# Table products, weight slots and the order of steps in a one-layer hybrid decoder kernel on eight cores

## The chip, the cores and the metric

The kernel runs on all 8 cores of one Trainium2 chip (trn2) as one program. The cores exchange nothing; each computes its share from its own copy of the inputs. The metric is the device time of the slowest core in microseconds, and the figure given for the kernel is the median of its timed executions.

## What is computed

One layer with two groups of heads reads one normalised input (adaLN modulation of RMSNorm); D_MODEL is 1024, the prompt has 1024 tokens, and there are 8 sample sequences of 8 new tokens with 4096 cached positions each:

```python
shift, scale, gate = split(silu(c) @ w_ada + b_ada)
h = rms_norm(x, norm_w) * (1 + scale) + shift
qa, fa, ia, ga, za, qb, kb, vb, zb = split(h @ w_in)          # nine sections of 512
# group A (HGRN2, 4 heads): forget gate f = lb + (1-lb) * sigmoid(fa), k = (1-lb) * sigmoid(-fa), v = ia
#   recurrent state over all positions, o_a = rms_norm(o * sigmoid(ga)) * silu(za)
# group B (differential attention, 4 heads): q, k normalised per half of 64, T5 bias table of 32 buckets,
#   softmax(q1 k1) - lam * softmax(q2 k2), times v; rms_norm; * silu(zb)
y = x + gate * (concat(o_a, o_b) @ w_out)
```

Outputs are y, the new k and v, and the recurrent states, for the prompt and for the samples.

## The kernel before

Core c owns 128 prompt tokens and one sample sequence (136 columns together, "own"); the other 896 prompt positions are "x_first" (512) and "x_second" (384). A core computes the sections QB, KB, ZB, QA, GA and ZA for its own 136 columns only ("own" units, plain fp32), V and K of group B and the forget gate and value of group A for all positions it needs ("tok", "pre" and "all" units). For these, weights and h are each split into a high part in fp32r and a rest, and each product is three matmuls (Wh hT-high, Wh hT-low, Wl hT-high; lines 1496 to 1498 and 1504 to 1506).

**Prologue.** `for l in range(N_ADA)` on TensorE (from line 1397) takes 16 blocks of w_ada, 512 KB each, in pairs: behind an odd l four column groups are multiplied (L1404, eight matmuls in the trace) and `wa_used` rises by 2. The blocks land in `raw`, a ring of RAW = 4 slots; SyncE's `load(l)` waits until the block four before has been used (lines 557 to 566), and SyncE's queue also brings par, constants, x_own, the four parts of x_first and, behind l = 5, the one-hot table (rel, buckets). In between TensorE makes the sum of squares of the own columns (l = 4, L1412), that of x_first (l = 11, L1416), and five products of the bias table, 512 columns each (l = 9, 11, 13, L1425). Product c >= 3 uses a bank again and waits until ScalarE has copied product c - 3 (`tab_ok`); ScalarE makes these copies (`copy_table`, L782) behind all its squares of x_first. Behind L1416 come ScalarE's root (`rsqrt`, L750 and L751), eight VectorE products (L1057), the copy of the modulation (L1060), its transposes (L1431) and then the units.

**Units and steps.** `plan()` writes 92 units in order; `schedule()` hangs every other step behind a unit: `put(u, (step, n))` appends it behind unit u, and each engine runs through the one list STEPS and executes its own part of each step, in that order. A step waits on semaphores of the others. Units alternate over three PSUM banks, so unit i waits until unit i - 3 has been read. A split of weight block r (ScalarE copy L813, VectorE difference L1114) is put behind the last unit that uses the block four before, ahead of the steps put by hand.

Steps that the change and the prediction touch, with their places before:

- `xb_sq`, `xb_sum` (behind units 5 to 7): squares of x_second and their sum; for k = 7 TensorE's part of `xb_sum` adds the partitions (L1532, behind unit 7). `xb_rs` (behind unit 8) is the root.
- `qk_sq(1)`, `qk_sum(1)`, `qk_norm(1)` (behind units 10, 11 and 12): norm of the own keys; `qk_sum` is L1526 on TensorE.
- `h_val`, `h_hi`, `h_lo` 16 to 23 (behind units 9 to 12): modulated x_second and its two parts (VectorE L1093 and L1105, ScalarE L831).
- `turn_keys(c)` (VectorE, two transposes, L1195), `score(c)` (TensorE, L1560, waits for both and for `add_bias(c - 2)`), `add_bias(c)` (VectorE, L1182): nine chunks of cached keys, behind units 11, 13, ..., 20. GpSimd gathers keys (L657) as the transposes free slots.
- `vx_sum(0)` (behind unit 14) and `vx_sum(1)` (behind unit 60): ScalarE copies and VectorE sums (L1120, three operations) the new tokens' values; the first waits for GpSimd's clearing of the pads, the second for `vx_mm(15)`.
- forget gate, head b: units 48 + 3b to 50 + 3b ("all"), then `f_scan(b)` (ScalarE Ln L948, VectorE scans L1303 to L1305, ScalarE Exp L951, VectorE product L1308), then `f_turn(b)` on TensorE (L1677, waits for `kd_ok`).
- behind unit 50, in this order: `split(12)`, `b_sum`, `b_out`, `f_scan(0)`, `gate_mm(1)`. `b_out` is ScalarE's root, which sets `brs_ok`. Behind unit 51 follow `gate_mm(2)` and `vx_mm(12)` on TensorE (L1609, L1520).
- `ends` (behind unit 60; VectorE L1317 to L1321, ScalarE L959 to L962), `lev_d(0)` (behind unit 61; L1338, then two Exp), and behind unit 62 `f_turn(3)` and `ends_turn` (TensorE L1684, then L1688).

Two more waits of TensorE inside these steps, the first in `vx_mm(12)` (index 4), the second in `ends_turn` between the four turns of L1684 and the four of L1688, where 4 means that both parts of `vx_sum(1)` are done:

```python
            if VX.index(r) == 4:
                pe.wait_ge(s["brs_ok"], 1)
...
            ins.then_inc(s["end_t"], 1)
            pe.wait_ge(s["vx_ok"], 4)
```

## Time and profile before

| | us |
|---|---|
| median of 3 executions (421.01 to 427.64) | 424.39 |
| time of the profiled execution | 416.49 |
| its span on the slowest core, core 0 | 414.7 |
| spans of the eight cores | 402.4 to 414.7 |
| TensorE matmul busy | 360.9 (87%) |
| TensorE weight load busy | 309.5 (75%) |
| VectorE busy | 176.0 (42%) |
| ScalarE busy | 141.8 (34%) |
| GpSimd busy | 54.2 (13%) |
| DMA moved | 66.70 MB, mean 161 GB/s |

"Idle before, releaser" in a timeline is the time that an engine stood idle ahead of the instruction, and the instruction or transfer that ended it. The granted clock (PEclk) is that of TensorE: 1.00 is 2.4 GHz and 0.50 is 1.2 GHz. A matmul's end is modelled, so neighbouring rows can overlap by some 0.1 us. L followed by a number is a line of the kernel.

### The profile page before, as it was taken

The page shows a single profiled execution, that of the slowest core. Times are in us where ns is not written, and L with a number is a line of the kernel's source. Part 1 is how long each engine was busy: PE and PEld are TensorE (multiplying, and loading weights), DVE is VectorE, ACT ScalarE, POOL GpSimd, SP SyncE. Part 2 cuts the span into 40 slices and gives each one's busy share as a digit, 9 for nine tenths or more (in the row PEclk, how much of TensorE's full clock was granted, in tenths as well). Part 3 has the DMA queues.
Part 4 walks back from the last instruction along what each step waited for, and adds up shares of the span by engine and source line. Part 5 has one row for each costly group of instructions (what it writes and reads, how often), then busy time and mean ns, then how long its engine had stood idle before and what let it go on. Part 6 is the DMA issues. An engine that isn't in the chain of part 4 may idle for free.

```text
span 414.7 us, 7593 instructions; the slowest of 8 cores (402.4 to 414.7 us)
## 1 busy us (share of the span) xinstructions
PE 360.9 (87%) x3192; PEld 309.5 (75%) x3192; DVE 176.0 (42%) x416; ACT 141.8 (34%) x271; POOL 54.2 (13%) x67
## 2 busy tenths in 40 slices
PE   1064879779979899999999999998999879999996
PEld 0030268678868798887679889987889769999995
DVE  0123468577886512152376240045533864221014
ACT  2221335534410223241643332464575452111110
POOL 0000000731431408610133000000000000000001
PEclk9995559689999999999999999999999969999999
DMA  6997789999355638781326567315231000030163
GB/s 147 245 264 267 226 298 291 314 274 337 113 196 155 213 145 290 225 307 70 104 62 201 171 203 198 108 52 201 91 128 38 2 2 2 3 131 2 39 200 120
DMA packets 21842, 66.70 MB, mean 161 GB/s; under 512 B 4576, under 2 KB 5794, under 8 KB 21808
## 3 DMA queue, kind: packets, MB, share of 16 engines
q1 hardware_dynamic: 15344, 45.03, 34.7%
q0 software_dynamic: 5824, 21.04, 15.4%
q8 instruction: 25, 0.41, 0.4%
q10 hardware_dynamic: 640, 0.15, 0.2%
q14 instruction: 9, 0.07, 0.1%
HBM read 63.48 MB, written 2.72 MB: 160 GB/s over the span
## 4 chain that ended last, share of the span: by engine, by line
PE 68%; DMA 10%; DVE 9%; ACT 5%; issue 4%; SPq 2%; DVEq 0%; ACTq 0%; PEldq 0%
DMA raw<-w_ada 8%; PE proj L1478 7%; PE proj L1504 7%; PE proj L1496 7%; PE proj L1505 6%; PE proj L1506 6%; PE proj L1497 6%; PE proj L1498 6%; PE proj L1448 3%; DMA raw<-w_in 3%; PE work L1560 2%; PE work L1404 2%; PE work L1595 2%; PE work L1736 2%; PE work L1659 1%
## 5 line engine op out<-in xcount | busy, mean ns | idle before, releaser
L1496 PE MATMUL proj<-Wh,hT 128*128 128x256 f32 x256 | 76.5, 299 | 0.0
L1497 PE MATMUL proj<-Wl,hT 128*128 128x256 f32 x256 | 72.7, 284 | 0.3 <-issue 0.3
L1498 PE MATMUL proj<-Wh,hT 128*128 128x256 f32 x256 | 72.6, 283 | 0.0
L1478 PE MATMUL proj<-hO,raw 128*128 128x136 f32 x384 | 53.8, 302 | 5.0 <-DMA raw<-w_in 3.6
L1478 PEld LDWEIGHTS proj<-hO,raw 128*128 128x128 f32 x384 | 51.2, 209 | 8.2 <-issue 7.5
L1504 PE MATMUL proj<-hT,Wh 128*128 128x344 f32 (+2 forms) x160 | 56.2, 351 | 0.0
L1505 PE MATMUL proj<-hT,Wh 128*128 128x344 f32 (+2 forms) x160 | 54.2, 339 | 0.1
L1506 PE MATMUL proj<-hT,Wl 128*128 128x344 f32 (+2 forms) x160 | 54.0, 338 | 0.0
L1496 PEld LDWEIGHTS proj<-Wh,hT 128*128 128x128 f32 x256 | 49.1, 192 | 3.1 <-issue 2.5
L1497 PEld LDWEIGHTS proj<-Wl,hT 128*128 128x128 f32 x256 | 49.2, 192 | 1.1 <-issue 1.0
L1498 PEld LDWEIGHTS proj<-Wh,hT 128*128 128x128 f32 x256 | 49.0, 192 | 0.0
L1404 PE MATMUL work<-raw,small 128*32 128x512 f32 x64 | 14.3, 980 | 28.3 <-DMA raw<-w_ada 28.3
L858 ACT ACTIVATE region<-proj 128x256 f32<-128x256 f32 x32 | 12.2, 380 | 74.3 <-PE proj L1498 61.9
L1504 PEld LDWEIGHTS proj<-hT,Wh 128*128 128x128 f32 x160 | 30.0, 188 | 6.2 <-issue 4.6
L1506 PEld LDWEIGHTS proj<-hT,Wl 128*128 128x128 f32 x160 | 30.1, 188 | 1.6 <-issue 0.3
L1505 PEld LDWEIGHTS proj<-hT,Wh 128*128 128x128 f32 x160 | 30.1, 188 | 1.4
L1114 DVE TENSOR_TENSOR Wl<-raw,Wh 128x1024 fp32r<-128x1024 f32 x13 | 15.7, 1223 | 33.6 <-ACT Wh L813 31.5
L1404 PEld LDWEIGHTS work<-raw,small 128*32 128x32 f32 x64 | 1.7, 132 | 36.0 <-issue 24.7
L730 POOL DMA_DIRECT2D sp<-region x1 | 0.6, 574 | 183.0 <-DVE region L1381 183.0
L1195 DVE STREAM_TRANSPOSE region<-region 128x1024 uint32<-128x1024 uint32 x16 | 18.9, 1222 | 8.1 <-PE work L1560 8.1
L657 POOL DMA_INDIRECT region<-cache_k,idx x16 | 15.7, 982 | 29.9 <-DVE region L1195 23.7
L744 ACT ACT_TABLE_LOAD x10 | 12.8, 1283 | 18.5 <-PE work L1677 7.0
(240 smaller groups left out, 530.6 us busy)
## 6 DMA issues: line engine op xcount, KB each, us to landing
raw<-w_in SPq DMA_DIRECT2D x37, 512.0 KB, 4.9
raw<-w_ada SPq DMA_DIRECT2D x24, 512.0 KB, 5.9
raw<-w_out SPq DMA_DIRECT2D x8, 384.0 KB, 3.7
region<-x_first SPq DMA_DIRECT2D x4, 512.0 KB, 15.3
region<-up_scratch POOLq DMA_DIRECT2D x4, 448.0 KB
region<-w_in SPq DMA_DIRECT2D x3, 512.0 KB, 6.0
region<-x_second SPq DMA_DIRECT2D x4, 384.0 KB, 8.7
raw<-w_out SPq DMA_DIRECT2D x2, 512.0 KB, 4.6
```

Source lines behind the costliest of these rows:

```text
L657: pool.indirect_dma_start(out=key_slot(n), out_offset=None, in_=cache_k, in_offset=bass.IndirectOffsetOnAxis(ap=idx_k[:, n:n + 1], axis=0) ...
L744: nc.scalar.preload_act_table_set(name)
L1114: tt(Wl[:, r % WS, :], weights_in(r)[0], Wh[:, r % WS, :].bitcast(F32), ALU.subtract).then_inc(s["split_ok"], 1)
L1195: nc.vector.transpose(KTs[:, (n % 2) * 2 * SEC:(n % 2 + 1) * 2 * SEC].bitcast(U32), key_slot(n).bitcast(U32)).then_inc(s["transposed"], 1)
L1404: ins = mm(W[32 * c:32 * c + 32, 2, :], silu_c[:, k, :], raw[:, (l - 1 + c // 2) % RAW, (c % 2) * SEC:(c % 2 + 1) * SEC], start=(k == 0), ...
L1478: ins = mm(bank[:, 0:OS], w[:, k * P:(k + 1) * P], hO[:, k, :], start=(k == 0), stop=(k == KT_N - 1))
L1496: mm(out, hT[:, k, 0, tok], wh, start=(k == 0), stop=False)
L1497: mm(out, hT[:, k, 0, tok], wl, start=False, stop=False)
L1498: ins = mm(out, hT[:, k, 1, tok], wh, start=False, stop=(k == KT_N - 1))
L1504: mm(bank[:, 0:c1 - c0], wh, hT[:, k, 0, c0:c1], start=(k == 0), stop=False)
L1505: mm(bank[:, 0:c1 - c0], wh, hT[:, k, 1, c0:c1], start=False, stop=False)
L1506: ins = mm(bank[:, 0:c1 - c0], wl, hT[:, k, 0, c0:c1], start=False, stop=(k == KT_N - 1))
```

## The change

The ring for the blocks of w_ada has six slots: four in `raw` and two in parts of `region` that hold nothing yet. Later loads use the four of `raw` as before. SyncE's order of the first transfers changes: the one-hot table goes behind l = 3, x_first's second and third parts go behind l = 4 and l = 5. TensorE's table products stand behind l = 5 (four of them) and l = 7 (one). The last sum of x_second becomes a step of its own, `xb_mm`, behind unit 8. `qk_sq(1)` goes ahead of the pieces 19 and 20, `qk_sum(1)` behind unit 12. `add_bias(c - 1)` goes ahead of `turn_keys(c + 1)`. `vx_sum(0)` goes behind unit 15, `vx_sum(1)` behind unit 62, ahead of `ends_turn`. `f_scan(b)` goes directly behind its last unit, ahead of the split and of the steps put by hand. The functions' arithmetic is unchanged.

```diff
--- before.py
+++ after.py
@@ -78,7 +78,7 @@
 R_N = 60
 SMALL = 906
 
-RAW = 4
+RAW, ARING = 4, 6
 WS = 4
 KVR, VR, KEYS = 3, 5, 5
 
@@ -206,16 +206,15 @@
     put(kb + 2, ("split", 3), ("qk_sum", 0))
     put(kb + 2, ("vx_mm", 2))
     put(kb + 4, ("vx_mm", 3))
-    put(va + 2, ("vx_sum", 0))
     for k in range(KT_N):
         put(kb + 1 + k // 3, ("xb_sq", k), ("xb_sum", k))
     put(kb + 3, ("qk_norm", 0))
-    put(kb + 4, ("xb_rs", 0), ("turn_keys", 0))
+    put(kb + 4, ("xb_mm", 0), ("xb_rs", 0), ("turn_keys", 0))
     pieces(kb + 5, 16, 19, c)
+    put(kb + 6, ("qk_sq", 1))
     pieces(kb + 6, 19, 21, c)
-    put(kb + 6, ("qk_sq", 1))
-    put(kb + 7, ("qk_sum", 1))
     pieces(kb + 7, 21, 22, c)
+    put(va, ("qk_sum", 1))
     pieces(va, 22, 24, c)
     put(va, ("qk_norm", 1))
     put(va + 2, ("h_split", 0))
@@ -223,9 +222,10 @@
     for c in range(NCH + 1):
         u = score_at[c]
         put(u, ("score", c))
-        put(u, ("turn_keys", c + 1))
         if c:
             put(u, ("add_bias", c - 1))
+        put(u, ("turn_keys", c + 1))
+    put(va + 3, ("vx_sum", 0))
     put(score_at[NCH], ("add_bias", NCH), ("s_max", 0))
     put(k0, ("s_turn", 0), ("s_turn", 1))
     put(k0 + 1, ("s_value", 0), ("s_value", 1), ("s_turn", 2), ("s_turn", 3))
@@ -258,14 +258,13 @@
     put(f0 + 1, ("b_sq", 0))
     put(f0 + 2, ("b_sum", 0), ("b_out", 0))
     for h in range(H):
-        put(f0 + 3 * h + 2, ("f_scan", h))
         put(f0 + 3 * h + 4 + h // 3, ("f_turn", h))
     for k in range(KT_N):
         put(f0 + 1 + k, ("gate_mm", k))
     put(f0 + KT_N + 1, ("gate_mod", 0))
     put(f0 + KT_N + 3, ("gate_turn", 0))
-    put(i0, ("vx_sum", 1))
     put(i0, ("ends", 0))
+    put(i0 + 2, ("vx_sum", 1))
     put(i0 + 2, ("ends_turn", 0))
     for n in range(len(LEVELS)):
         put(i0 + 1 + n, ("lev_d", n))
@@ -287,6 +286,8 @@
     steps += [("h_own", 0)] + after.pop(-1)
     for i, unit in enumerate(UNITS):
         steps.append(("unit", i))
+        if unit[0] == "all" and unit[3] == 2:
+            steps.append(("f_scan", unit[2]))
         while split < len(HEAVY) and LAST[split - WS] <= i:
             steps.append(("split", split))
             if HEAVY[split][0] == IA:
@@ -418,6 +419,8 @@
     assert at_keys + NTAB <= xb_at and xb_at + KT_N * XB <= RW - KT_N * XA
     sqa = [flat(KV[:, 1 + j // 2])[:, XA * (j % 2):XA * (j % 2 + 1)] for j in range(SQA)]
     direct = [flat(KV[:, j]) for j in range(DIRECT)]
+    spare = [region[:, 6 * H * OS:6 * H * OS + DM], region[:, at_q + 16 * 32:at_q + 16 * 32 + DM]]
+    assert 6 * H * OS + DM <= at_b and at_q + 16 * 32 + DM <= at_keys
 
 
     KTn = region[:, 0:2 * PRE].rearrange("p (i n) -> p i n", i=2)
@@ -496,12 +499,28 @@
     N_OWN = index_among(F0, "own")
     own_raw = {QB: qN, KB: kO, ZB: zB, QA: qA, GA: gA, ZA: zA}
 
+    def ada_loads(n):
+
+        return len(range(n, N_ADA, ARING))
+
     def slot(load):
-        return raw_in[load % RAW], 16 * (load // RAW + 1)
+        if load < N_ADA:
+            n = load % ARING
+            return raw_in[n] if n < RAW else direct_in[n - RAW], 16 * (load // ARING + 1)
+        return raw_in[load % RAW], 16 * ((load - N_ADA) // RAW + 1 + ada_loads(load % RAW))
+
+    def direct_full(r):
+
+        return 16 * (1 + (ada_loads(RAW + r) if RAW + r < ARING else 0))
+
+    def ada_slot(load):
+
+        n = load % ARING
+        return raw[:, n, :] if n < RAW else spare[n - RAW]
 
     def weights_in(r):
 
-        return (direct[r], direct_in[r], 16) if r < DIRECT else (raw[:, load_of("split", r) % RAW, :], *slot(load_of("split", r)))
+        return (direct[r], direct_in[r], direct_full(r)) if r < DIRECT else (raw[:, load_of("split", r) % RAW, :], *slot(load_of("split", r)))
 
     def vx_bank(n):
 
@@ -554,16 +573,17 @@
 
         def load(l):
 
-            if l >= RAW:
-                was, n = LOADS[l - RAW]
+            ring = ARING if l < N_ADA else RAW
+            if l >= ring:
+                was, n = LOADS[l - ring]
                 if was == "split" and n in VX:
                     sp.wait_ge(s["vx_used"], VX.index(n) + 1)
                 sp.wait_ge(*{"ada": (s["wa_used"], n + 1), "gate_mm": (s["gate_used"], n + 1), "split": (s["split_ok"], n + 1),
                              "unit": (s["proj_done"], n + 1)}[was])
-            to = raw[:, l % RAW, :]
+            to = ada_slot(l) if l < N_ADA else raw[:, l % RAW, :]
             what, n = LOADS[l]
             if what == "ada":
-                sp.dma_start(to, w_ada[n // 2, :, (n % 2) * DM:(n % 2 + 1) * DM]).then_inc(raw_in[l % RAW], 16)
+                sp.dma_start(to, w_ada[n // 2, :, (n % 2) * DM:(n % 2 + 1) * DM]).then_inc(slot(l)[0], 16)
             elif what == "gate_mm":
                 sp.dma_start(to, w_ada[n, :, 2 * DM:3 * DM]).then_inc(raw_in[l % RAW], 16)
             elif what == "split":
@@ -582,10 +602,10 @@
             if l == 1:
                 sp.dma_start(cst[:, 0:C_BLK], a["constants"][:, 0:C_BLK]).then_inc(cst_in, 16)
                 sp.dma_start(hO[:, :, :], a["x_own"]).then_inc(xo_in, 16)
-            if l in (2, 3, 4, 6):
-                k = {2: 0, 3: 2, 4: 4, 6: 6}[l]
+            if l in (2, 4, 5, 6):
+                k = {2: 0, 4: 2, 5: 4, 6: 6}[l]
                 sp.dma_start(xA[:, k:k + 2, :], a["x_first"][:, k:k + 2, :]).then_inc(xa_in[k // 2], 16)
-            if l == 5:
+            if l == 3:
                 for g in range(2):
                     rows = slice(64 * g, 64 * g + 33)
                     sp.dma_start(rel[rows, :], a["rel"]).then_inc(hot_in, 16)
@@ -1402,7 +1422,7 @@
 
                 for c in range(4):
                     ins = mm(W[32 * c:32 * c + 32, 2, :], silu_c[:, k, :],
-                             raw[:, (l - 1 + c // 2) % RAW, (c % 2) * SEC:(c % 2 + 1) * SEC],
+                             ada_slot(l - 1 + c // 2)[:, (c % 2) * SEC:(c % 2 + 1) * SEC],
                              start=(k == 0), stop=(k == KT_N - 1))
                 ins.then_inc(s["wa_used"], 2)
             if l == 4:
@@ -1414,10 +1434,10 @@
             if l == 11:
                 pe.wait_ge(s["sq_added"], KT_N - 1)
                 mm(W[:, 1, :], ones, sqa[0], start=True, stop=True).then_inc(s["sq_used"], 1)
-            if l in (9, 11, 13):
+            if l in (5, 7):
 
                 pe.wait_ge(hot_in, 64)
-                for c in range(l - 9, min(l - 7, TCH)):
+                for c in range(4) if l == 5 else range(4, TCH):
                     w = min(512, NTAB - 512 * c)
                     if c >= 3:
                         pe.wait_ge(s["tab_ok"], c - 2)
@@ -1526,10 +1546,9 @@
                 ins = mm(to[:, j, :], left, pairs(of)[:, j, :], start=True, stop=True)
             ins.then_inc(done, 1)
 
-        def xb_sum(k):
-            if k == KT_N - 1:
-                pe.wait_ge(s["sq_added"], 2 * (KT_N - 1))
-                mm(W[:, 0, 0:XB], ones, sqb[0], start=True, stop=True).then_inc(s["sq_used"], 1)
+        def xb_mm(_):
+            pe.wait_ge(s["sq_added"], 2 * (KT_N - 1))
+            mm(W[:, 0, 0:XB], ones, sqb[0], start=True, stop=True).then_inc(s["sq_used"], 1)
 
         def qk_sum(j):
             pe.wait_ge(cst_in, 32)
@@ -1763,7 +1782,7 @@
                 ins = mm(W[:, 1, hs], KDs[0:QS, h, :], vx[0:QS, hs], start=True, stop=True)
             ins.then_inc(s["ds_done"], 1)
 
-        part = {f.__name__: f for f in (unit, xb_sum, vx_mm, qk_sum, score, s_turn, s_value, s_sel, gate_mm, gate_turn, key_sum,
+        part = {f.__name__: f for f in (unit, xb_mm, vx_mm, qk_sum, score, s_turn, s_value, s_sel, gate_mm, gate_turn, key_sum,
                                         a_score, a_turn, a_value, b_sum, f_turn, ends_turn, lev_p, diag, s_start, o,
                                         o_sum, state)}
         for step, n in STEPS:
```

## Rows read from the trace of the kernel before

**Rows 1.** TensorE, DMA and others in the chain that ended last: shares of the span.

```profile
PE 68%; DMA 10%; DVE 9%; ACT 5%; issue 4%; SPq 2%; DVEq 0%; ACTq 0%; PEldq 0%
```

**Rows 2.** Timeline of TensorE, 38 to 54 us: start, length, instruction, [idle before <- releaser].

```profile
38.18 1.93 PE L1404 MATMUL work<-raw,small 128*32 128x512 f32 x8 [0.58 <-DMA raw<-w_ada]
40.04 1.13 PE L1425 MATMUL proj<-region 33*128 33x512 f32 x4
42.62 1.24 PE L1404 MATMUL work<-raw,small 128*32 128x512 f32 x8 [1.45 <-DMA raw<-w_ada]
43.79 2.08 PE L1416 MATMUL work<-region,cst 128*128 128x512 f32 x2
...
53.58 1.11 PE L1431 MATMUL work<-cst,region 128*128 128x128 f32 x4 [0.91 <-DVE region L1060]
```

**Rows 3.** Windows: stretch, length, TensorE busy (matmuls), PEclk, DMA share, GB/s.

```profile
28.00:32.00 4.00, 1.48 (x8) 0.72 1.00 262
36.00:40.00 4.00, 3.42 (x16) 0.50 0.41 113
75.67:80.92 5.25, 5.25 (x20) 0.50 0.94 316
87.73:91.15 3.42, 3.42 (x17) 0.50 0.99 297
334.62:340.30 5.68, 5.68 (x27) 0.50 0.01 3
```

**Rows 4.** Timeline of VectorE in the prologue.

```profile
47.28 4.91 DVE L1057 TENSOR_TENSOR region<-region 128x512 f32<-128x512 f32 x8 [10.85 <-ACT region L751]
```

**Rows 5.** Timeline of TensorE on core 1, 40 to 50 us.

```profile
49.00 0.97 PE L1431 MATMUL work<-cst,region 128*128 128x128 f32 x4 [2.73 <-DVE region L1060]
```

**Rows 6.** Timeline of TensorE, 84 to 122 us.

```profile
86.97 0.92 PE L1532 MATMUL work<-region,cst 128*128 128x384 f32 x2 [2.14 <-DVE region L1011]
...
119.83 1.08 PE L1560 MATMUL work<-region 128*32 128x128 f32 x32 [2.49 <-DVE small L1182]
```

**Rows 7.** Timeline of VectorE, 95 to 116 us.

```profile
95.96 0.62 DVE L1105 SCALAR_TENSOR_TENSOR hT<-region,small,hT 128x384 fp32r<-128x384 f32 x1 [0.75 <-issue]
...
102.83 2.37 DVE L1195 STREAM_TRANSPOSE region<-region 128x1024 uint32<-128x1024 uint32 x2 [2.02 <-PE work L1560]
...
113.54 2.13 DVE L1120 TENSOR_TENSOR region<-work,region 8x512 f32<-8x512 f32 x3 [0.45 <-ACT region L874]
```

**Rows 8.** Timeline of TensorE, 279 to 336 us.

```profile
279.55 0.62 PE L1520 MATMUL work<-raw,small 128*8 128x128 f32 x16
...
285.64 0.98 PE L1677 MATMUL work<-cst,region 128*128 128x128 f32 x7 [1.49 <-DVE region L1308]
...
334.62 1.11 PE L1684 MATMUL work<-cst,region 128*128 128x128 f32 x4 [4.53 <-DVE region L1321]
```

**Rows 9.** Chain that ended last, 273 to 287 us: start, length, what.

```profile
274.55 0.94 ACT Wh L813
275.51 1.28 ACT L744
...
278.24 0.73 DVE region L1291
```

**Rows 10.** Timeline of ScalarE, 322 to 337 us.

```profile
322.93 1.25 ACT L948 ACTIVATE region<-region,small 128x1032 f32<-128x1032 f32 x1
326.72 0.95 ACT L951 ACTIVATE region<-region 128x896 f32<-128x896 f32 x1 [2.54 <-DVE region L1305]
...
336.31 0.59 ACT L955 ACTIVATE region<-work 128x512 f32<-128x512 f32 x1
```

**Rows 11.** Timeline of VectorE, 328 to 336 us.

```profile
328.91 2.13 DVE L1120 TENSOR_TENSOR region<-work,region 8x512 f32<-8x512 f32 x3
...
334.48 0.89 DVE L1338 TENSOR_TENSOR region<-region 128x128 f32<-128x128 f32 x4
```

**Rows 12.** Chain that ended last, 335 to 337 us.

```profile
335.74 0.85 PE work L1688 x4
```

## The prediction

> **What bounds the kernel now.** I read the chain that ended last first: 68% of the span is TensorE's matmuls, 10% DMA, 9% VectorE, 5% ScalarE [rows 1]. So the end is moved by time in which TensorE waits, by time in which its clock is at the lower of its two levels (1.2 instead of 2.4 GHz), or by removed matmuls; the change removes no matmul. I then went through TensorE's timeline and listed every idle stretch over 0.25 us. After the first own-token unit starts at 56.1 us they add up to 18.2 us; before it TensorE mostly waits for w_ada. Three places belong to the change.
>
> Place 1, the prologue. TensorE waits for pairs of modulation blocks [rows 2]. Only four slots exist, so while TensorE waits for a pair the queue has nothing further to bring: in 36 to 40 us the DMA engines are busy to 0.41, against 1.00 in 28 to 32 us [rows 3]. The sum of squares L1416 starts only after the sixth block (l=10, 11) and ends at 45.87; from there ScalarE's root takes 1.41 us and eight VectorE products 4.91 us [rows 4], 52.19 in all, then the copy of mod and L1431 at 53.58. Two things finish almost together on this core: VectorE at 52.19 and the last modulation product at 52.68. On core 1 VectorE alone is last: TensorE waits 2.73 us for its copy [rows 5]. So what counts is when L1416 ends, 6.98 us ahead of L1431 at the least (0.73 more on this core).
>
> Place 2, units 7 to 17 (84 to 128 us). TensorE waits 2.14 us for VectorE's second sum of squares, and 2.49 us ahead of the scores at 119.83 [rows 6]. After the first of these the clock is at 0.50 for 3.42 us [rows 3], 1.7 us lost. In between VectorE is the tight engine, but it waits itself: 0.75 us, 2.02 us (turn_keys(1) needs score(0), which stands behind qk_sum(1)), and 0.45 us followed by 2.13 us of vx_sum(0) [rows 7].
>
> Place 3, the forget-gate stage. TensorE waits 1.49 us ahead of f_turn(0) and 4.53 us ahead of ends_turn [rows 8].
>
> **The change part by part, and its cost.**
>
> *Six slots, table products earlier.* Nothing is added or removed: 16 loads of 512 KB, five table products, the same bytes in front of each block but for the order of the one-hot table and two parts of x. Loads l=10, 11 no longer wait for l=6, 7. The empty 0.59 of the stretch 36 to 40 us is 2.4 us; the sixth pair can land that much sooner, so TensorE starts it at 40.2 instead of 42.62. It is free then: the fifth pair is done when today's table products start, at 40.04 [rows 2], and these are gone from there. Moved ahead, product c=3 waits for a table copy that ScalarE makes after all squares of x's first part; that holds the fourth pair by some 0.8 us, inside the 2.4. On this core the spare 0.73 us comes on top, as the last product then ends about 50. Bounds: at most the wait of 1.45 us ahead of the sixth pair, the 1.13 of table products ahead of it, 1.04 if L1416 runs at the full clock (half of its 2.08) [rows 2] and the spare, 4.4 in all; at least about 0.5 (third rival). I take **-2.5**, near the measured empty stretch. POOL's queue gets its table earlier, but there it waits for x_second; SP gets ahead at the start, and its later loads follow units.
>
> *xb_mm behind unit 8.* The sums are ready at 86.97, a unit of own tokens is 2 us at the full clock, so unit 8 covers the wait: 2.14 and the 1.7 of lower clock go from TensorE. But its next need is VectorE's chain (h_val, h_lo, turn_keys), which starts at 94.1 whatever TensorE does, as qk_norm(0) and turn_keys(0) fill VectorE until then. So this gain is not added; it lets score(0) be early.
>
> *qk_sq(1), qk_sum(1), add_bias ahead of turn_keys, vx_sum(0) a unit later.* Score(0) no longer stands behind qk_sum(1). On VectorE up to score(3), 0.75 + 2.02 + 0.45 + 2.13 = 5.35 us go [rows 7]. Of this about 0.35 comes back, because turn_keys(3) now waits for score(2) itself. Score(3) comes 5.0 us earlier than 119.83. vx_sum(0) falls behind turn_keys(4), where VectorE waited 1.54 us for TensorE, and add_bias, 0.6 us each, now runs while TensorE scores: enough to keep the 5.0 up to score(8). POOL's key gathers wait for the transposes, which come earlier too, so they shift along. TensorE now stands up to 2.8 us ahead of score(2), where it stood 0.61. Bounds: -6.5 if the small waits up to score(8) go too, -3 if that new wait brings the lower clock for one such stretch (1.7). I take **-5.0**.
>
> *f_scan ahead of the split.* For f_scan(0) this has a victim. vx_mm(12), behind unit 51, waits for brs_ok, ScalarE's root in b_out(0). Today ScalarE goes: split copy 0.94, table load, root, ready at 278.24 [rows 9], and vx_mm(12) runs unhindered at 279.55 [rows 8]. After the change it goes from 274.55: table load 1.28; Ln of f_scan, VectorE's scans and Exp, 4.73 us together (322.93 to 327.66, the same steps of f_scan(3)) [rows 10]; split copy 0.94; root 1.45 (from 276.79, where the load ends, to 278.24). With some 0.05 between steps that is 283.0. TensorE waits 3.4 us, does unit 52 (4.0 us) and reaches f_turn(0) at 287.6 instead of 285.64: **+2.0**, the 1.49 us that f_scan(0) saves already counted. Queued behind that wait are unit 52 and, through f_turn(0), ScalarE's next sigmoids. For heads 1 and 2 TensorE has no wait at f_turn, so there is nothing to gain. A pause of that length also costs clock. Of the pauses seen, those of 3.60 us at 72.1 and 4.53 us at 330.1 were followed by 5.25 and 5.68 us of matmuls at 0.50, the one of 2.14 us by 3.42 us [rows 3]; half of each is lost, 1.7 to 2.8. I take **+2.0** more, with 0 and 3.4 as ends.
>
> *vx_sum(1) two units later.* Ahead of `ends` VectorE saves 2.13 us [rows 11]; moving f_scan(3) ahead of split(15) saves ScalarE's 0.94 but puts VectorE's 1.2 us of the same split on the path. So ends_turn's first four turns start at 332.8 instead of 334.62. But the second four wait for vx_ok=4, that is for vx_sum(1), and this now stands behind lev_d(0) and f_turn(3): VectorE's lev_d(0) ends at 333.55 (0.89 after 332.7), ScalarE's two exponentials, unit copy and f_turn copy take 1.5 (from 335.37, where lev_d(0) ends today, to 336.9 [rows 10, 11]), its vx copy 0.5, VectorE's three sums 2.1: 337.8. Today they start at 335.74 [rows 12]. **+2.1**, with TensorE waiting 1.9 us less in front and 4 us in between. From there to the end TensorE has no idle stretch that could absorb it. The clock is at its lower level here before and after; ends +1.5 and +3.5.
>
> **Sum:** -2.5 -5.0 +2.0 +2.0 +2.1 = **-1.4 us**. The profiled execution has a span of 414.7 and a time of 416.49; this gives 415.1, a ratio of 0.997. The median shown, 424.39, lies 1.9% above the profiled execution, and I assume that the same holds after: **423.0 us**.
>
> **A rule against the trace.** The DMA engines moved 262 GB/s in 28 to 32 us at a busy share of 1.00 [rows 3], although they had work queued all the time. The Trainium skill (HBM Reference, its opening table and the note on the shared domain) says that two cores share one memory domain of about 716 GB/s and get about 358 each. The trace stays below that share in most full stretches, which agrees with shared memory as the limit.
>
> **The rivals.**
>
> 1. *The first half pays more, and the new pauses leave the clock up* (0.24). Prologue -4, place 2 -6, pauses +2.0 and +2.1, nothing for the clock: -5.9, 418.4 us. For it: on core 1 and others the pause of 2.49 us at the scores also brought the lower clock, which would go. Against it: the two long pauses on this core brought the lower level, and the new one is nearly as long.
>
> 2. *The pause ahead of vx_mm(12) decides, and the kernel gets slower* (0.16). The clock falls for twice the short stretch (6.8 us, -3.4 lost), so that mechanism costs 5.4. With place 2 at -3.5 (clock lost there once) and the prologue at -2: -5.5 +5.4 +2.1 = +2.0, 426.4 us. It decides from the point where the first half gives less than this pause and the one in ends_turn cost, 7.5. The Trainium skill (TensorE: Matmul & The Clock Gate, "HAM oscillation — how this bites in real kernels") warns that waits of TensorE between bursts bring it back to half rate; the trace agrees, with 0.50 behind each of the three pauses named above.
>
> 3. *Memory sets the prologue, not slots* (0.12). If the sixth pair comes at 262 GB/s, its 1.05 MB need 4.0 us after 38.18 and land at 42.2, against 42.62. The prologue then gives 0.5 and the sum is +0.6, 425.0 us. All eight cores fill the gap at the same time, which speaks for it; the 316 GB/s of the stretch at 75.67 us [rows 3] speaks against it. [...]
>
> My forecast (net -4 to +1) has 0.48.
>
> **The numbers.** Predicted 423.0. All best ends together (-4.4, -6.5, +2.0, 0, +1.5) give -7.4 us, 417.0; all worst ends (-0.5, -3.0, +2.0, +3.4, +3.5) give +5.4, 429.8. The range 416.0 to 427.5 holds the three rivals and the best corner, with one microsecond for the spread of a median whose runs reach from 421.0 to 427.6, and leaves out the worst corner, where several bad ends would have to meet. A measurement of this kernel can tell about 2% (8.5 us) from no change: faster by that needs all best ends and more, 0.09; slower by that is beyond the sum of the worst ends, 0.03; the rest 0.88.
>
> **What the profile after would show.** L1416 ends near 43.5, L1431 starts near 51, no DMA stretch near 0.4 ahead of it. No wait at xb_mm; the wait ahead of score(2) grows to 2 to 3 us and the one ahead of score(3) is below 0.5. TensorE waits some 3.4 us ahead of L1520 behind unit 51, for ScalarE's L751, and f_turn(0) follows unit 52 without a wait. The wait ahead of L1684 falls to 2.7 us, and a new one of 4 us, for VectorE's L1120, stands ahead of L1688. The forecast is wrong if either of the two new waits is missing, if key gathers land too late for the earlier transposes, or if the prologue keeps its length.

## The result

The changed kernel ran in 430.75 us (median of 22 executions, 419.93 to 439.02), the kernel before in 419.62 (22 executions beside them). The ratio is 1.0091 [1.0063, 1.0119]: about 3.8 us slower, clear of noise and well under the 2% (8.5 us) of the prediction. I had forecast 423.0 against 424.39, a ratio of 0.997. In some executions the four cores of one die show a lower granted clock than the others and take longer; the ratios leave such executions out, the core means below such dies, and the medians neither, which is why the two medians lie further apart than the ratio.

The ratio goes by the slowest core. In the six executions behind it the slowest core's span lies 8.3 us above the mean of the eight, against 5.0 to 5.9 in the three larger sets of executions of the kernel before. What widened the distance is not shown. By core means the loss is smaller, 1.1 to 2.5 us (412.1 against 409.6 to 411.0).

In the profiled execution of the changed kernel cores 0 and 1 have mean clocks of 0.894 and 0.889, the others 0.947 to 0.958, so I read cores 2 to 7, and core 4 in the rows. From line 550 on, lines have moved by 19 or 20 against before: L1404 is L1424, L1416 is L1436, L1425 is L1445, L1431 is L1451, L1520 is L1540, L1560 is L1579, L1609 is L1628, L1684 and L1688 are L1703 and L1707. In the kernels tried below they differ by one or two from these.

Timeline of TensorE in the profile after, core 4: start, length, instruction, [idle before <- releaser].

```profile
29.62 1.63 PE L1445 MATMUL proj<-region 33*128 33x512 f32 x2 [3.62 <-ACT region L802]
...
35.82 1.58 PE L1424 MATMUL work<-region,small 128*32 128x512 f32 x8
37.34 1.12 PE L1436 MATMUL work<-region,cst 128*128 128x512 f32 x2
...
41.47 1.06 PE L1424 MATMUL work<-raw,small 128*32 128x512 f32 x8 [1.83 <-DMA raw<-w_ada]
45.45 1.11 PE L1451 MATMUL work<-cst,region 128*128 128x128 f32 x4 [2.91 <-DVE region L1080]
...
100.99 1.24 PE L1579 MATMUL work<-region 128*32 128x128 f32 x32 [3.02 <-DVE region L1215]
...
267.53 0.62 PE L1540 MATMUL work<-raw,small 128*8 128x128 f32 x16 [3.26 <-ACT region L771]
...
295.36 0.64 PE L1628 MATMUL work<-raw,small 128*32 128x256 f32 x8 [1.54 <-DMA raw<-w_ada]
...
321.88 0.66 PE L1703 MATMUL work<-cst,region 128*128 128x128 f32 x4 [2.57 <-DVE region L1341]
326.83 1.01 PE L1707 MATMUL work<-cst,region 128*8 128x128 f32 x4 [4.29 <-DVE region L1140]
```

Read against [rows 2, 6, 8]: the wait of 2.14 us at the sum of x_second (xb_mm) and the 1.49 us ahead of f_turn(0) are gone, the 4.53 us ahead of `ends_turn` has become 2.57. In exchange there are four new ones: 3.62 us ahead of the fourth table product, 3.02 ahead of score(2), 3.26 ahead of vx_mm(12), 4.29 between the two halves of `ends_turn`; and a fifth, 1.54 us ahead of gate_mm(7), that I had not thought of. The last one waits for a load from w_ada.

Windows of the profile after, core 4, behind three of these: stretch, length, busy time and instructions of PE, PEld, DVE, ACT and POOL, PEclk, DMA share, GB/s.

```profile
101.50:104.90 3.40, 3.40 (x37) 3.05 (x26) 3.40 (x8) 0.00 (x0) 2.36 (x2) 0.54 0.48 154
268.80:272.20 3.40, 3.40 (x15) 3.40 (x14) 0.58 (x2) 0.00 (x0) 0.00 (x0) 0.53 0.89 320
323.40:330.20 6.80, 3.37 (x16) 3.12 (x17) 4.21 (x10) 1.82 (x5) 0.00 (x0) 0.52 0.01 2
```

TensorE has no idle time in the first two, at a clock of 0.54 and 0.53: each lost some 1.7 us to the lower of the two clock levels.

To put numbers on the stages I took the start of the first unit as zero on each core and compared the medians over cores (eight before, cores 2 to 7 after) of when TensorE starts a step. After minus before, in us:

| step | shift | what it shows |
|---|---|---|
| score(3) | -3.45 | middle stage |
| gate_mm(0) | -4.45 | middle stage, complete |
| f_turn(0) | -0.61 | +3.84 for the wait at vx_mm(12) and the clock behind it |
| f_turn(3) | +1.18 | +1.8, most of it gate_mm(7): -0.67 ahead of it at f_turn(1), +0.92 at it |
| second half of ends_turn | +3.25 | +2.07 for vx_sum(1) |
| end | +3.2 | |

In this pair of executions the first unit itself starts 1.5 us earlier by the same medians, but on the latest core at 56.6 us against 56.1 before. One pair does not carry far, and the kernels tried below share one prologue or the other. With the old prologue (five traces) the median core starts its first unit at 53.4 to 53.7 us and the latest at 55.0 to 57.9; with the changed one (nine traces) at 52.0 to 53.1 and 54.5 to 56.6. So the changed prologue is worth about 0.8 us, and about 1 on the latest core. The middle stage scatters too: from the first unit to gate_mm(0) the mean over the cores without a lowered clock is 206.2 us after and 210.2 before, but 206.6 to 209.8 in the six other traces with the changed middle stage and prologue, and 210.2 to 212.4 in the six traces with the old middle stage. Over all of them the middle stage gives 3.6 us and not 4.45.

### The profile page after: what moved, and what is told of

Read it like the earlier page. It is cut to its first block, busy times and chain, and to the rows that moved or that the text cites. A ratio compares the mean times of both kernels' runs of the same rounds, so it can differ in the third digit from the quotient of the medians.

```text
span 427.7 us, 7593 instructions; the slowest of 8 cores (404.6 to 427.7 us)
## 1 busy us (share of the span) xinstructions
PE 376.8 (88%) x3192; PEld 324.9 (76%) x3192; DVE 173.9 (41%) x416; ACT 142.2 (33%) x271; POOL 54.1 (13%) x67
## 4 chain that ended last, share of the span: by engine, by line
PE 72%; DVE 9%; DMA 8%; ACT 6%; SPq 3%; issue 2%; DVEq 0%; ACTq 0%
PE proj L1498 9%; PE proj L1516 7%; PE proj L1518 6%; PE proj L1517 6%; PE proj L1524 6%; PE proj L1525 6%; PE proj L1526 6%; DMA region<-w_ada 4%; DMA raw<-w_in 3%; PE proj L1468 3%; PE work L1579 2%; PE work L1614 2%; PE work L1657 2%; PE work L1645 2%; DMA raw<-w_ada 2%; PE work L1678 2%
## 5 line engine op out<-in xcount | busy, mean ns | idle before, releaser
L1516 PE MATMUL proj<-Wh,hT 128*128 128x256 f32 x256 | 80.1, 313 | 0.0
L1517 PE MATMUL proj<-Wl,hT 128*128 128x256 f32 x256 | 75.6, 295 | 0.0
L1518 PE MATMUL proj<-Wh,hT 128*128 128x256 f32 x256 | 75.5, 295 | 0.0
L1524 PE MATMUL proj<-hT,Wh 128*128 128x344 f32 (+2 forms) x160 | 59.3, 371 | 0.0
L1498 PE MATMUL proj<-hO,raw 128*128 128x136 f32 x384 | 53.4, 300 | 4.6 <-DMA raw<-w_in 3.2
L1525 PE MATMUL proj<-hT,Wh 128*128 128x344 f32 (+2 forms) x160 | 57.0, 356 | 0.1
L1526 PE MATMUL proj<-hT,Wl 128*128 128x344 f32 (+2 forms) x160 | 56.8, 355 | 0.0
L1516 PEld LDWEIGHTS proj<-Wh,hT 128*128 128x128 f32 x256 | 53.0, 207 | 3.6 <-issue 3.2
L1517 PEld LDWEIGHTS proj<-Wl,hT 128*128 128x128 f32 x256 | 53.1, 208 | 0.9 <-issue 0.8
L1518 PEld LDWEIGHTS proj<-Wh,hT 128*128 128x128 f32 x256 | 53.1, 207 | 0.0
L1524 PEld LDWEIGHTS proj<-hT,Wh 128*128 128x128 f32 x160 | 32.5, 203 | 7.2 <-issue 5.1
L1526 PEld LDWEIGHTS proj<-hT,Wl 128*128 128x128 f32 x160 | 32.6, 204 | 1.7 <-issue 0.3
L1525 PEld LDWEIGHTS proj<-hT,Wh 128*128 128x128 f32 x160 | 32.6, 204 | 1.4 <-issue 0.2
L1424 PE MATMUL work<-raw,small 128*32 128x512 f32 x48 | 9.9, 906 | 21.0 <-DMA raw<-w_ada 21.0
L1134 DVE TENSOR_TENSOR Wl<-raw,Wh 128x1024 fp32r<-128x1024 f32 x13 | 15.6, 1223 | 17.1 <-ACT Wh L833 14.7
L1424 PEld LDWEIGHTS work<-raw,small 128*32 128x32 f32 x48 | 1.2, 129 | 26.4 <-issue 18.4
L692 POOL DMA_INDIRECT region<-cache_v,idx x16 | 15.8, 988 | 32.0 <-PE work L1614 20.1
```

What stands on the lines that cost most here:

```text
L692: pool.indirect_dma_start(out=flat(value_slot(n)), out_offset=None, in_=cache_v, in_offset=bass.IndirectOffsetOnAxis(ap=idx_v[:, n:n + 1], ...
L1134: tt(Wl[:, r % WS, :], weights_in(r)[0], Wh[:, r % WS, :].bitcast(F32), ALU.subtract).then_inc(s["split_ok"], 1)
L1498: ins = mm(bank[:, 0:OS], w[:, k * P:(k + 1) * P], hO[:, k, :], start=(k == 0), stop=(k == KT_N - 1))
L1516: mm(out, hT[:, k, 0, tok], wh, start=(k == 0), stop=False)
L1517: mm(out, hT[:, k, 0, tok], wl, start=False, stop=False)
L1518: ins = mm(out, hT[:, k, 1, tok], wh, start=False, stop=(k == KT_N - 1))
```

## The experiments

"Core mean" is the mean span of the cores that count for it, over all timed executions, less that of the kernel before on the same chip; the standard error of such a difference is 0.5 to 1.4 us. The changed kernel itself has 412.1; the kernel before had 409.6, 410.9, 410.9 and 411.0 in its four sets of executions beside the experiments. Where no ratio is given, too few executions bear one, and the core mean and the trace must do.

**Both late moves undone.** The changed kernel with `f_scan` and `vx_sum(1)` where they were:

```diff
-        if unit[0] == "all" and unit[3] == 2:
-            steps.append(("f_scan", unit[2]))
...
+        put(f0 + 3 * h + 2, ("f_scan", h))
...
+    put(i0, ("vx_sum", 1))
     put(i0, ("ends", 0))
-    put(i0 + 2, ("vx_sum", 1))
```

> The changed kernel with f_scan and vx_sum(1) at their old places. Waits theory (the waits ahead of vx_mm(12), of gate_mm(7) and between the two halves of ends_turn carry the loss: 3.8, 1.8 and 2.1 us from unit 0 on, in the traces): all three gone, the prologue and the scores stage kept, so about 7.7 us less than the changed kernel and 3.9 us less than before, ratio to before 0.991. Memory theory (six slots spread the prologue over the cores, and the slowest one pays): still no faster than before, 1.000 to 1.005, with the first unit of the slowest core as late as before.

Measured: 0.9895 [0.9832, 0.9957], 413.49 against 418.03, core mean -5.9. The first half of the change is a gain of 4 to 6 us; what makes the changed kernel slower than before lies in these two moves.

**Only `f_scan` undone** (the first two pieces of that diff).

> The changed kernel with only f_scan back behind the split and b_out, all four heads. Waits theory: the waits ahead of vx_mm(12) (3.27 us) and gate_mm(7) (1.1 to 3 us) go and f_turn(0) waits 1.5 us again; 5.6 us less than the changed kernel, 1.8 less than before, ratio 0.996. Memory theory: 1.003 to 1.009.

Measured: 0.9923 [0.9891, 0.9955], core mean -3.2. Timeline of TensorE, core 4:

```profile
277.32 0.98 PE L1695 MATMUL work<-cst,region 128*128 128x128 f32 x7 [1.50 <-DVE region L1327]
...
324.15 0.66 PE L1702 MATMUL work<-cst,region 128*128 128x128 f32 x4 [2.38 <-DVE region L1340]
329.10 1.02 PE L1706 MATMUL work<-cst,region 128*8 128x128 f32 x4 [4.29 <-DVE region L1139]
```

These are the waits above 0.25 us left from 260 to 300 and from 318 to 345 us: the 1.50 of before at f_turn(0) is back, and the ones at vx_mm(12) and gate_mm(7) are both gone.

**Only `vx_sum(1)` undone** (the third piece).

> The changed kernel with only vx_sum(1) back ahead of ends. Waits theory: the wait of 4.29 us ahead of L1707 goes, the one ahead of L1703 grows from 2.57 by about 2.1, so 2.1 us less than the changed kernel, ratio to before 1.004. If the two halves of ends_turn did not matter, 1.009 as the changed kernel.

Measured: 1.0006 [0.9972, 1.004], core mean -0.2. TensorE, core 4: one wait ahead of `ends_turn`, as in [rows 8], and none between the halves; gate_mm(7) still waits, 1.28 us on this core.

```profile
279.85 1.04 PE L1540 MATMUL work<-raw,small 128*8 128x128 f32 x16 [3.26 <-ACT region L771]
...
336.04 1.12 PE L1703 MATMUL work<-cst,region 128*128 128x128 f32 x4 [4.73 <-DVE region L1341]
```

From these three: `f_scan` costs 5.7 us (core means -0.2 against -5.9; +5.6 by the steps), `vx_sum(1)` 2.7 (-3.2 against -5.9; 2.07 by the steps).

**Only `f_scan(0)` undone**, to tell whether the wait at gate_mm(7) follows from the one at vx_mm(12) or has a cause of its own.

```diff
-        if unit[0] == "all" and unit[3] == 2:
+        if unit[0] == "all" and unit[3] == 2 and not (unit[2] == 0):
...
+        if h == 0:
+            put(f0 + 3 * h + 2, ("f_scan", h))
```

> The changed kernel with only f_scan(0) back behind b_out; f_scan(1) to f_scan(3) stay ahead of their splits. Queue theory (gate_mm(7) waits because its load stands on SyncE's queue behind the load for split(14), which waits for split(13), and that stands behind f_scan(1)): no wait ahead of vx_mm(12), but 1 to 3 us ahead of gate_mm(7) stay; 3.8 us less than the changed kernel, ratio 1.000. If the late vx_mm(12) itself made the load late, that wait goes too, and the ratio is 0.996.

No ratio came of it (four executions, 422.62 to 448.51); core mean -1.0, standard error 1.1. The trace is plain. TensorE, core 4, all its waits from 262 to 305 us:

```profile
279.48 0.98 PE L1698 MATMUL work<-cst,region 128*128 128x128 f32 x7 [1.50 <-DVE region L1330]
300.77 0.64 PE L1630 MATMUL work<-raw,small 128*32 128x256 f32 x8 [0.92 <-DMA raw<-w_ada]
```

vx_mm(12) no longer waits, gate_mm(7) still does, 0.65 to 2.60 us on the eight cores. So it belongs to a later `f_scan`. SyncE's queue in the kernel before and then in the profile after (issues: start, length, instruction; core 4) shows how:

```profile
292.02 0.33 SPq L553 DMA_DIRECT2D raw<-w_in  x1
...
292.87 0.50 SPq L568 DMA_DIRECT2D raw<-w_ada  x1
```

```profile
288.21 0.33 SPq L572 DMA_DIRECT2D raw<-w_in  x1
...
289.06 0.50 SPq L588 DMA_DIRECT2D raw<-w_ada  x1
```

and VectorE, on the same core, before (with the `vx_mm` of TensorE behind it) and after:

```profile
288.23 1.23 DVE L1114 TENSOR_TENSOR Wl<-raw,Wh 128x1024 fp32r<-128x1024 f32 x1 [5.77 <-ACT Wh L813]
...
291.33 0.62 PE L1520 MATMUL work<-raw,small 128*8 128x128 f32 x16
```

```profile
285.91 1.09 DVE L1328 TENSOR_TENSOR region<-region 128x896 f32<-128x896 f32 x1 [1.02 <-ACT region L971]
286.92 1.22 DVE L1134 TENSOR_TENSOR Wl<-raw,Wh 128x1024 fp32r<-128x1024 f32 x1
```

The load for gate_mm(7) (raw<-w_ada) stands behind the load of weight block 14 (raw<-w_in), which needs the slot of split(13). L1134 is the difference of split(13); it now comes behind the whole of f_scan(1) and ends at 288.14, and the w_in load goes out at 288.21. The first unit starts at 54.58 on this core before and at 47.98 after, so relative to it the w_ada load goes from 238.29 to 241.08, 2.8 us later, while TensorE reached that point earlier than before. Before there was no wait at gate_mm(7), after it is 1.1 to 2.0 us on cores 2 to 7. Before, the same slot was free of split(13) at 289.46, and the w_in load waited until 292.02 for the other user of the slot, `vx_mm` (L1520, done at 291.95). So the split had 2.5 us to spare; relative to the first unit it became 5.3 us later, and 2.8 of these reach the load.

**Single parts on the kernel before.** The prologue alone is the changed kernel with `schedule()` of before (and `xb_sum`); the middle stage alone is the kernel before with the changed `schedule()` but for the two late moves (and `xb_mm`); the third has `f_scan` alone:

```diff
-        put(f0 + 3 * h + 2, ("f_scan", h))
...
         steps.append(("unit", i))
+        if unit[0] == "all" and unit[3] == 2:
+            steps.append(("f_scan", unit[2]))
```

> The kernel before with only the prologue of the change: six slots, SyncE's order, table products at l=5 and l=7; steps as before. Slots theory: the first unit starts 1.5 us earlier on the median core, as in the changed kernel, and the end moves with it: ratio 0.996. Memory theory: the DMA engines are full anyway, and the slowest core's first unit is as late as before: 0.999 to 1.005.

> The kernel before with only the middle steps of the change: xb_mm, qk_sq(1), qk_sum(1), add_bias ahead of turn_keys, vx_sum(0) a unit later. If the order of these steps is what gains between the first unit and the fourth score (3.5 to 4 us less in the changed kernel's trace), ratio 0.990 to 0.992. If that gain came from the earlier transfers of the prologue, below 1 us, 0.998 to 1.000.

> The kernel before with only f_scan ahead of its split and of b_out. Waits theory: 3.3 us of wait ahead of vx_mm(12), clock at the lower level behind it, 1 to 3 us of wait ahead of gate_mm(7), the 1.5 us ahead of f_turn(0) and 1 us ahead of ends gone: +4 to +5.5 us, ratio 1.010 to 1.013. If f_scan ahead helps as such and only its company in the change hurts, 0.995 to 1.000.

None gave a ratio. Core means against before: -0.3, -2.8 and +5.8. The last is clear, agrees with the 5.7 from above, and shows the same waits (3.27 us at vx_mm(12), 0.6 to 3.0 at gate_mm(7)). The middle stage shows its new wait without any other part of the change (TensorE, core 2):

```profile
106.18 1.08 PE L1559 MATMUL work<-region 128*32 128x128 f32 x32 [3.02 <-DVE region L1195]
```

With the prologue alone the median core's first unit starts at 52.6 us (53.7 before) and the latest at 55.1 (56.1), but the core mean of -0.3 has an error near 1 us; hence the next two.

**The prologue in halves.** Six slots with the table products and SyncE's order as before, and the reverse, table products behind l = 5 and l = 7 and the new order with four slots:

```diff
-            if l in (9, 11, 13):
+            if l in (5, 7):
...
-                for c in range(l - 9, min(l - 7, TCH)):
+                for c in range(4) if l == 5 else range(4, TCH):
```

> The kernel before with only the ring of six slots; table products and SyncE's order as before. Slots theory: pairs of blocks land earlier after 30 us, but the table products stand ahead of the sixth pair's sum as before, so at most 0.5 to 1 us, ratio 0.998 to 1.000. Memory theory: the cores' first units spread more and the slowest is no earlier, 1.000 to 1.003.

> The kernel before with only the table products at l=5 and l=7 and SyncE's new order, four slots. If the table products ahead of the sixth pair's sum set the prologue's end, 0.5 to 1 us, ratio 0.998; if the fourth product's wait for ScalarE's copy (behind all squares of x_first) holds the fourth pair and its slots, 1.000 to 1.003.

Slots alone: 0.9983 [0.9919, 1.0046], core mean -0.6, first unit at 51.9 on the median core and 53.7 on the latest. Table products alone: 1.0053 [1.0019, 1.0087], core mean +1.9, first unit at 56.6 and 60.5. TensorE of the second, core 4, all its waits from 30 to 50 us:

```profile
31.74 2.07 PE L1425 MATMUL proj<-region 33*128 33x512 f32 x2 [3.46 <-ACT region L782]
40.82 1.93 PE L1404 MATMUL work<-raw,small 128*32 128x512 f32 x8 [2.21 <-DMA raw<-w_ada]
48.89 1.26 PE L1404 MATMUL work<-raw,small 128*32 128x512 f32 x8 [2.40 <-DMA raw<-w_ada]
```

The fourth product stops TensorE for 3.46 us with a pair of blocks ready behind it, and with it the slots; with four of them, later pairs arrive late. Six slots absorb that and little more. In 36 to 40 us the DMA engines are busy to 0.79 to 0.95 on all eight cores with the slots alone, but to only 0.24 to 0.58 on five of the eight (0, 1, 2, 5 and 7) in the changed kernel, which fits slots held by the pair that stands behind the fourth product. ScalarE in the profile after, core 4, shows why it waits:

```profile
28.45 0.63 ACT L797 ACTIVATE region<-region 128x512 f32<-128x512 f32 x1 [0.17 <-DVE region L1031]
28.99 1.07 ACT L802 ACTIVATE region<-proj 128x512 f32<-128x512 f32 x2
```

The copy starts right behind the last square of x_first (29.08), and every square waits for VectorE. So the fourth product, moved ahead by six blocks (from l = 11 to l = 5), stands ahead of the moment at which its bank can be free.

**`vx_sum(1)` moved alone on the kernel before.**

```diff
-    put(i0, ("vx_sum", 1))
     put(i0, ("ends", 0))
+    put(i0 + 2, ("vx_sum", 1))
```

> The kernel before with only vx_sum(1) behind unit 62, ahead of ends_turn. Waits theory: the wait ahead of ends_turn's first half falls from 4.5 to 2.4 us, a new one of 4.3 us stands ahead of the second half, +2 us in all, ratio 1.004 to 1.006. If only the first half matters, 0.995.

No ratio; core mean +1.5, and waits of 2.37 and 4.29 us at the two halves on core 2 (2.4 and 4.3 expected). It costs by itself, whatever `f_scan` does.

**A repair from what was seen.** `f_scan(0)` to `(2)` back, f_scan(3) ahead of split(15) as in the change, and `vx_sum(1)` only one unit later, ahead of `lev_d(0)`. Then the same with the prologue of before (`m_best`), and the same with qk_norm(1) behind unit 18, after the keys that TensorE waits for:

```diff
-    put(i0 + 2, ("vx_sum", 1))
+    put(i0 + 1, ("vx_sum", 1))
...
-    put(va, ("qk_norm", 1))
...
+    put(va + 6, ("qk_norm", 1))
```

> The changed kernel with f_scan(0) to f_scan(2) at their old places, f_scan(3) ahead of split(15), and vx_sum(1) behind unit 61, ahead of lev_d(0). Waits theory: no wait ahead of vx_mm(12) and gate_mm(7); ends_turn's first half starts 1.9 us earlier than with both steps back, its second half follows at once or within 2 us, 0.7 us earlier: ratio to before 0.987 to 0.990, about 0.002 below the kernel with both back. If the order around ends does not matter, the same as that one, 0.9895.

> The same kernel as a_best (f_scan(0) to (2) back, f_scan(3) ahead of split(15), vx_sum(1) behind unit 61), timed again in more rounds beside the next one. Waits theory: ratio to before 0.988 to 0.991.

> The steps of a_best with the prologue of before: four slots, table products at l=9, 11, 13. If the prologue of the change gives 1 to 1.5 us on the slowest core, this is 0.003 above a_best_again; if six slots give nothing because the memory is full (the kernel with the prologue alone showed no gain on its cores: 409.3 against 409.6 us), it is level with it or up to 0.002 below.

> a_best with qk_norm(1) moved from behind unit 12 to behind unit 18. Theory: the wait of 3 to 3.8 us ahead of score(2), with the lower clock behind it, is VectorE's chain through qk_norm(1) (1.5 us of work and 0.7 us of wait ahead of turn_keys(2)); it falls below 1.5 us and the lower clock behind it goes: 2 to 3.5 us less than a_best, ratio to before 0.980 to 0.984. If another input of score(2) is late (a key gather), the wait stays and the ratio is that of a_best, 0.986 to 0.990.

The first gave no ratio (core mean -4.2); repeated it gave 0.9859 [0.9793, 0.9925], core mean -5.8. That is level with the kernel that has both late moves undone (-5.9): the 0.7 us expected from the new order at `ends` (the traces have 0.5 to 0.8 from gate_mm(0) to the end) is too small for these executions. With the prologue of before: 0.9899 [0.9844, 0.9955], core mean -5.0, so the changed prologue is worth 0.8 us there, which the error covers but the first units bear out. With qk_norm(1) out of the way: **0.9792 [0.9735, 0.9849]**, 410.47 against 418.15, core mean -8.1, the fastest of all. TensorE of this kernel, core 4, and one window:

```profile
99.20 1.08 PE L1581 MATMUL work<-region 128*32 128x128 f32 x32 [0.67 <-DVE region L1217]
...
315.20 0.66 PE L1705 MATMUL work<-cst,region 128*128 128x128 f32 x4 [2.57 <-DVE region L1343]
317.36 0.70 PE L1709 MATMUL work<-cst,region 128*8 128x128 f32 x4 [1.50 <-DVE region L1142]
```

```profile
99.00:102.00 3.00, 2.80 (x47) 2.60 (x48) 2.16 (x7) 0.95 (x1) 1.17 (x2) 1.00 0.71 198
```

The wait ahead of score(2) fell from 3.02 to 0.67 us (0.62 to 1.46 on the cores) and the clock behind it is 1.00 instead of 0.54; between the halves of `ends_turn` 1.50 us stand instead of 4.29.

## Why the prediction was wrong, step by step

**Held.** The wait at vx_mm(12) (3.4 forecast, 3.26 measured), the lower clock behind it and their sum at f_turn(0) (+4.0, measured +3.84). The two waits of `ends_turn` (2.7 and 4, measured 2.57 and 4.29) and their cost (+2.1, measured +2.07). At xb_mm no wait over 0.25 us is left on cores 2 to 7.

**The step that failed: "For heads 1 and 2 TensorE has no wait at f_turn, so there is nothing to gain".** I stopped at "nothing to gain" and did not ask what those moves delay. They put split(13) behind f_scan(1), SyncE's next load behind split(13), and the load for gate_mm(7) behind that. My sentence that SyncE's "later loads follow units" was wrong too: this one follows a split, and splits were what the change moved. Cost +1.6 to +1.8 us, with nothing in the sum for it; the kernel that undoes f_scan(0) alone keeps this wait, and the one that undoes all four has none.

**The middle stage was mis-sized.** -5.0 forecast, -4.45 measured in the one pair (-3.45 by score(3)) and -3.6 over all traces. I had the wait ahead of score(2) "up to 2.8 us", and gave the lower clock behind it only as the end of the range. It was 3.0 to 3.8 us on cores 2 to 7 and brought that clock on all of them, 3.4 to 6.8 us long. Moving qk_norm(1) took most of the wait and the low clock away and made a kernel that gains 2.3 us more (core means -8.1 against -5.8).

**The prologue was mis-sized.** -2.5 forecast, about -0.8 measured over all traces. The price came from the empty DMA stretch of one core. On that core, 0, it held: L1416 (now L1436) ends at 43.69 and L1431 (now L1451) starts at 50.66, forecast near 43.5 and 51, and the first unit starts at 53.2 against 56.1. But core 0 was the latest of the eight before, and where its DMA engines were busy to 0.41 in 36 to 40 us, the other seven had 0.53 to 0.91: they had less to gain. The second error is the fourth table product. I gave it a wait of 0.8 us and called it hidden; it was 3.0 to 3.8 on cores 2 to 7, it is paid (the table products alone make the kernel slower), and it left the low DMA stretch that the forecast wanted gone on five cores. On core 4 L1416 came early (L1436 at 37.34), but a wait of 1.83 us for the eighth pair (41.47) followed. My third rival (a gain of 0.5) was near in its number, not in its cause: slots alone do bring the first unit forward, to 51.9 us from 53.7.

**The sum.** With the first two terms over all traces and the other three from the pair: -0.8 - 3.6 + 3.84 + 1.8 + 2.07 = +3.3 us, against a forecast of -1.4, a measured 3.8 for the slowest core and 1.1 to 2.5 by core means. Of the gap of 4.7, 1.8 is the queue, 1.7 the prologue, 1.4 the middle stage. The direction was that of my second rival (+2.0), which had the pause at vx_mm(12) and a clock lost in the middle stage. But its pause cost 3.8 and not 5.4, and it too had nothing for the queue wait of 1.8; that these two cancel is luck.

## What to carry to other kernels

When a step is moved ahead of another, follow what the delayed one releases through every queue to its last user: here a split delayed by a scan held a slot, the slot held a load, and an unrelated load stood behind it in the same queue. A move with nothing waiting for its result can still cost. Here a wait of 3 us on TensorE cost its length and about 1.7 us of clock on top; before accepting one, look which short step of the releasing engine can be put behind it.

## What the runs showed of the hardware

**Two neighbouring cores got unequal shares of memory, and the slower one sets the time.** Windows of the profile after, cores 4 and then 5, the same columns as above:

```profile
12.00:28.00 16.00, 9.05 (x38) 4.78 (x38) 5.64 (x20) 4.99 (x12) 0.00 (x0) 1.00 1.01 335
```

```profile
12.00:28.00 16.00, 4.99 (x21) 3.29 (x22) 1.76 (x14) 3.71 (x7) 0.00 (x0) 1.00 0.99 281
```

Both have a busy share near 1, core 4 moves 335 GB/s and core 5 281, and their first units start at 47.98 and 56.58 us. In its own 12 to 28 us each core of the changed kernel moves 268 to 343 GB/s, but the four pairs of neighbours 626, 616, 616 and 608 together. In the kernel before, the pairs moved 570, 583, 567 and 569 at busy shares of 0.96 to 1.03, so a share near 1 does not mean that the rate is at its limit. The Trainium skill (HBM Reference, opening table and the note below it) gives a domain of two cores about 716 GB/s and each core about 358 when both stream. The nearly equal sums agree with a shared limit, lower here than the page's; the even split does not hold, and the metric is the slower core's. That a shorter prologue on one core comes out of its neighbour's share fits these numbers, but no kernel was run on one core of a pair to test it, so it stays open.

**The clock.** On cores 2 to 7 of the changed kernel the pauses of 2.97 to 3.79 us ahead of score(2) and of 3.26 to 3.28 us ahead of vx_mm(12) all brought the lower level. In the kernel before, the pause at the sum of x_second (2.14 us, 2.65 on one core) brought it on four of the eight cores and the one of 2.5 us ahead of score(3) on the other four. Yet the 2.57 us ahead of `ends_turn` brought it on all six cores, and 3.20 us ahead of a unit at 74.5 us on core 7 left it at 1.00. So the length of a pause alone does not tell. In the kernel with 0.62 to 1.46 us ahead of score(2) the clock stayed at 1.00 behind it on all eight cores. The Trainium skill (TensorE: Matmul & The Clock Gate, "HAM oscillation — how this bites in real kernels") warns of waits between bursts; most of the longer pauses here agree.
